# Attention in pairs: both copies of the turned probabilities made by ScalarE, the first between its two exponentials

## The chip, the cores and the metric

The kernel runs on one core of a Trainium2 chip. The metric is the device time of one execution in microseconds (us); the kernel before took 3123.44 us, the median of three runs (3118.12, 3123.44 and 3124.4).

The engines are named as the profile names them: PE is TensorE (PEld its weight loads), DVE VectorE, ACT ScalarE, POOL GpSimd, SP SyncE. Each works through its own list of instructions in order; semaphores hold one engine until another has come far enough.

## What is computed

Two transformer blocks over 512 tokens of width 1024. The first has a gated feed-forward part, a mixer with two attention branches and another feed-forward part; the second has a mixer with attention and retention, and a layer of 16384 experts. The change touches the three attentions alone. Cut to these, the reference is:

```python
def dilated_group(q, k, v, window, dilation):        # 3 groups x 4 heads, width 64
    offs = jnp.arange(window // dilation + 1) * dilation
    ...
    s = jnp.einsum('bqhe,bqnhe->bqhn', qb, kg).astype(jnp.float32) * scale
    s = jnp.where(valid[None, :, None, :], s, -jnp.inf)
    lse = jax.nn.logsumexp(s, axis=-1)
    p = jnp.exp(s - lse[..., None])
    o = jnp.einsum('bqhn,bqnhe->bqhe', p.astype(v.dtype), vg)

def dsa_branch(...):                                 # 8 heads, 128 keys chosen per query
    iscore = jnp.where(causal[None], iscore, -jnp.inf)
    _, sel = lax.top_k(iscore, topk)
    ...
    p = jax.nn.softmax(s, axis=-1)
    return jnp.einsum('bhqk,bqkr->bqhr', p.astype(c_kv.dtype), ckv_sel)

def mla_group(...):                                  # 8 heads, causal
    s = jnp.einsum('bqhd,bkhd->bhqk', qb, k).astype(jnp.float32)
    s = jnp.where(mask[None, None], s, -jnp.inf)
    p = jax.nn.softmax(s, axis=-1).astype(v.dtype)
    return jnp.einsum('bhqk,bkhd->bqhd', p, v)
```

## The kernel before

The program is a chain of stages, each a block in which every engine has its list, and each block ends in a join of all engines. Three of the blocks are made by one function, `stage_attention_pairs` (L1290): "dil" for the dilated branch, "dsa" for the branch with chosen keys, and "mla" in the second block of the model; their tiles carry these tags (`dil_prob`, `dsa_prob`, `mla_prob`). The last two come through `latent_pairs` (L2734).

An item is one head with 128 queries. Its scores are as wide as its keys: 768 columns in dil for all 16 items, and 128, 256, 384 and 512 columns in dsa and mla, eight items of each, in this order. Two items make a pair (numbers 2p and 2p+1). Step p of the loops does this on the engines:

- PE makes the scores of pair p (L1333), turns the probabilities of the first item of pair p−1 (L1341, transposes of 128 columns into the one buffer `turn_ps`), multiplies pair p−2's turned probabilities with the values (L1350) and turns the second item of pair p−1. Matrix products all show as L173. Since `turn_ps` exists once, each turn waits until the one before it is copied out (semaphore `prob_out`), and the scores of the next pair stand behind the second turn in PE's list.
- DVE takes the scores of both items of pair p out of PSUM with the bias added, and their smallest negative as the row's maximum (L1374; a read of the accumulator follows each). Then it copies the turned probabilities of pair p−1's first item from PSUM to `prob_t` (L1381). Then for each item of pair p it waits for the exponential, takes the reciprocal of the sum (L1385) and scales the probabilities by it (L1387).
- ACT makes the two exponentials of pair p with their sums (L1400, followed by a read of the accumulator), then the copy of pair p−1's second turned item (L1407), then two copies of finished values (L1411).

Where a call gives `beside`, DVE ends its step with work of another kind: rounds of the selection of the 128 best keys for dsa, each a MAX8 (L1477) and a MATCH_REPLACE8 (L1478) over one row of scores. In dil these are two rounds in steps 0, 2, 4, 6 and three in 1, 3, 5, 7; in dsa one round in each of the first twelve steps, over 512 columns; mla has none.

Of the kernel before, what the change touches and what calls it, by code (L numbers as in the profile page):

```python
# [23 lines left out]
ACT = mybir.ActivationFunctionType  # L24
# [1265 lines left out]
def stage_attention_pairs(nc, b, tag, items, width, scale, bias_in=None, beside=None):  # L1290

    N = len(items)
    NP = N // 2
    with ExitStack() as own:
        neg = own.enter_context(nc.sbuf_tensor(f"{tag}_neg", [P, 2, width], F32))
        prob = own.enter_context(nc.sbuf_tensor(f"{tag}_prob", [P, 4, width], F32))
        prob_t = own.enter_context(nc.sbuf_tensor(f"{tag}_prob_t", [P, 4, width], F32))
# [8 lines left out]
        prob_up = b.sem(f"{tag}_prob_turned")  # L1306
        prob_out = b.sem(f"{tag}_prob_t_out")
        values_up = b.sem(f"{tag}_pair_values_up")
        value_out = b.sem(f"{tag}_value_out")
        flat = b.ps[:, :, :].rearrange("p k n -> p (k n)")  # L1310
        size = [bias.shape[-1] for _p, bias, _v, _d in items]

        def turn_ps(n):
            return flat[:, 2048:2048 + size[n]]

        def score_ps(n):
            return flat[:, (n % 2) * 1024:(n % 2) * 1024 + size[n]]

        def value_ps(n):
            at = DV * (n % 2)  # L1320
            return b.ps[at:at + DV, 6 + n % 2, 0:P]

        with nc.Block() as block:
# [40 lines left out]
            @block.vector  # L1364
            def _(dve):
                if bias_in:
                    dve.wait_ge(bias_in, 16)
                for p in range(NP + 1):
                    for n in (2 * p, 2 * p + 1):
                        if p < NP:  # L1370
                            dve.wait_ge(scores_up, p + 1)
                            if n >= 2:
                                dve.wait_ge(exp_done, n - 1)
                            nc.vector.tensor_tensor_reduce(neg[:, n % 2, 0:size[n]], score_ps(n), items[n][1], -scale, 3e38,  # L1374
                                                           ALU.add, ALU.min, neg_max[:, n:n + 1]).then_inc(biased, 1)
                    if p >= 1:
                        n = 2 * p - 2
                        dve.wait_ge(prob_up, n + 1)
                        if p >= 3:
                            dve.wait_ge(values_up, p - 2)  # L1380
                        nc.vector.tensor_copy(prob_t[:, n % 4, 0:size[n]], turn_ps(n)).then_inc(prob_out, 1)  # L1381
                    for n in (2 * p, 2 * p + 1):
                        if p < NP:
                            dve.wait_ge(exp_done, n + 1)
                            nc.vector.reciprocal(inverse[:, n:n + 1], total[:, n:n + 1]).then_inc(inverted, 1)  # L1385
                            dve.wait_ge(inverted, n + 1)
                            nc.vector.tensor_scalar(prob[:, n % 4, 0:size[n]], prob[:, n % 4, 0:size[n]], inverse[:, n:n + 1], None,  # L1387
                                                    ALU.mult).then_inc(scaled, 1)
                    if beside and p < NP:
                        beside(dve, p)  # L1390

            @block.scalar
            def _(act):
                for p in range(NP + 2):
                    for n in (2 * p, 2 * p + 1):
                        if p < NP:
                            act.wait_ge(biased, n + 1)
                            if n >= 4:
                                act.wait_ge(prob_up, n - 3)
                            nc.scalar.activation(prob[:, n % 4, 0:size[n]], neg[:, n % 2, 0:size[n]], ACT.Exp, bias=neg_max[:, n:n + 1],  # L1400
                                                 scale=-1.0, accum_out=total[:, n:n + 1]).then_inc(exp_done, 1)
                    if 0 <= p - 1 < NP:
                        n = 2 * p - 1
                        act.wait_ge(prob_up, n + 1)
                        if p >= 3:
                            act.wait_ge(values_up, p - 2)
                        nc.scalar.activation(prob_t[:, n % 4, 0:size[n]], turn_ps(n), ACT.Copy).then_inc(prob_out, 1)  # L1407
                    if p >= 2:
                        for n in (2 * p - 4, 2 * p - 3):
                            act.wait_ge(values_up, p - 1)  # L1410
                            nc.scalar.activation(items[n][3], value_ps(n), ACT.Copy).then_inc(value_out, 1)  # L1411
# [1524 lines left out]
```

## Time and profile before

| what | us |
|---|---|
| median of three runs | 3123.44 |
| lowest and highest run | 3118.12, 3124.4 |
| span of the profiled execution | 3120.1 |
| PE busy in it | 2864.6 (92%) |
| DVE busy | 2048.4 (66%) |
| ACT busy | 1072.6 (34%) |
| POOL busy | 822.4 (26%) |

The span runs from the first to the last instruction of the one execution that was profiled; the page gives no other time of this execution. Busy shares are averages over all stages. A matrix product counts as busy while it is in the pipeline, so PE's share is not a share of its peak.

In timelines a row gives the start, the length, the engine, the line, the operation, what is written and what is read, and in brackets the idle time of this engine just before the row and what ended it; a row without brackets follows the row before it on its engine with almost no idle time. Neighbours on one engine overlap a little in these rows. The granted clock (PEclk) is a mean of TensorE's two levels, 1.2 and 2.4 GHz, over the stretch: 1.00 is the upper and 0.50 the lower.

### The profile page before, as it was taken

How to read it: one execution, taken by the hardware profiler on the slowest of the kernel's cores; microseconds unless marked ns; L12 is line 12 of the kernel's file. 1: busy time of each engine (PE TensorE's matmuls, PEld its weight loads, DVE VectorE, ACT ScalarE, POOL GpSimd, SP SyncE). 2: the span in 40 equal slices, each digit the busy share in tenths (PEclk: the TensorE clock that was granted, in tenths of full speed). 3: DMA queues.
4: the chain of work that ended last, by engine and by line, in shares of the span. 5: the costliest groups of instructions: out<-in, count | busy, mean ns of one | idle time of the engine just before them, and what ended most of it. 6: DMA issues, size and time to landing. Idle time of an engine off the chain costs nothing. (4 is left out here: it accounts for less than half of the span.)

```text
span 3120.1 us, 37658 instructions
## 1 busy us (share of the span) xinstructions
PE 2864.6 (92%) x14102; PEld 2419.0 (78%) x14102; DVE 2048.4 (66%) x3560; ACT 1072.6 (34%) x1575; POOL 822.4 (26%) x534
## 2 busy tenths in 40 slices
PE   4999997987789799997998789999999999999998
PEld 4788885875467688886865579999989999898776
DVE  6773855547852433334546359989689898898887
ACT  1321214224342422223224243555533333333333
POOL 0000000000001000000000134766777777776230
PEclk9999997988899899998998899999999999999999
DMA  7774731200023132331300123565798888888995
GB/s 277 244 254 149 243 121 68 92 26 16 21 68 102 54 108 94 95 94 54 103 9 11 64 88 128 183 193 181 244 346 329 318 332 329 305 335 312 349 347 195
DMA packets 298428, 536.70 MB, mean 172 GB/s; under 512 B 12600, under 2 KB 193180, under 8 KB 280476
## 3 DMA queue, kind: packets, MB, share of 16 engines
q1 hardware_dynamic: 211712, 375.07, 35.2%
q0 software_dynamic: 36864, 134.23, 11.9%
q10 hardware_dynamic: 49692, 25.28, 2.9%
q8 instruction: 99, 1.62, 0.2%
q14 instruction: 61, 0.50, 0.0%
HBM read 495.73 MB, written 38.80 MB: 171 GB/s over the span
## 5 line engine op out<-in xcount | busy, mean ns | idle before, releaser
L173 PE MATMUL ps<-query_h_hi,expert_u_hi 128*128 128x384 f32 (+1 forms) x1152 | 401.1, 348 | 3.2 <-ACT expert_u_hi L2298 2.3
L173 PE MATMUL ps<-query_h_lo,expert_u_hi 128*128 128x384 f32 (+1 forms) x1152 | 397.2, 345 | 0.0
L2037 POOL TENSOR_TENSOR expert_u_lo<-feat,expert_u_hi 128x1024 fp32r<-128x1024 f32 x142 | 349.4, 2462 | 126.5 <-ACT expert_u_hi L2298 125.1
L173 PE MATMUL ps<-expert_v_hi,expert_w_hi 128*128 128x512 f32 x768 | 303.0, 394 | 9.8 <-DVE expert_w_lo L2205 7.2
L173 PE MATMUL ps<-expert_v_hi,expert_w_lo 128*128 128x512 f32 x768 | 301.0, 392 | 0.0
L173 PE MATMUL ps<-expert_v_lo,expert_w_hi 128*128 128x512 f32 x768 | 300.9, 392 | 0.0
L173 PE MATMUL ps<-ffn_h_hi,ffn_w_hi 128*128 128x512 f32 x704 | 279.1, 396 | 7.2 <-DVE ffn_h_lo L636 5.5
L2210 DVE TENSOR_TENSOR expert_v_lo<-peer_s,expert_v_hi 128x1024 fp32r<-128x1024 f32 x128 | 204.1, 1594 | 122.2 <-ACT expert_v_hi L2306 121.1
L173 PE MATMUL ps<-ffn_h_hi,ffn_w_lo 128*128 128x512 f32 x704 | 276.6, 393 | 0.0
L173 PE MATMUL ps<-ffn_h_lo,ffn_w_hi 128*128 128x512 f32 x704 | 276.5, 393 | 0.0
L221 DVE TENSOR_TENSOR ffn_w_lo<-ffn_w_raw,ffn_w_hi 128x2048 fp32r<-128x2048 f32 x66 | 151.1, 2290 | 150.3 <-ACT ffn_w_hi L217 150.3
L173 PE MATMUL ps<-query_h_hi,expert_u_lo 128*128 128x384 f32 (+1 forms) x1152 | 230.0, 340 | 0.1
L173 PEld LDWEIGHTS ps<-query_h_hi,expert_u_hi 128*128 128x128 f32 x1152 | 218.8, 190 | 11.8 <-issue 3.9
L2320 ACT ACTIVATE tok<-ps 128x384 f32<-128x384 f32 x128 | 63.1, 493 | 471.4 <-PE ps L173 449.4
L173 PEld LDWEIGHTS ps<-query_h_lo,expert_u_hi 128*128 128x128 f32 x1152 | 218.6, 190 | 7.9
L173 PEld LDWEIGHTS ps<-query_h_hi,expert_u_lo 128*128 128x128 f32 x1152 | 203.4, 188 | 5.4 <-POOL expert_u_lo L2037 0.4
L217 ACT ACTIVATE ffn_w_hi<-ffn_w_raw 128x2048 fp32r<-128x2048 f32 x66 | 126.2, 1912 | 175.3 <-PE ps L173 155.3
L2306 ACT ACTIVATE expert_v_hi<-peer_s 128x1024 fp32r<-128x1024 f32 x128 | 135.0, 1054 | 146.8 <-PE ps L173 146.8
L173 PEld LDWEIGHTS ps<-expert_v_hi,expert_w_hi 128*128 128x128 f32 x768 | 144.4, 188 | 52.2 <-issue 23.9
L1055 POOL COPY idx_k<-latents 128x128 f32<-128x128 f32 x4 | 1.0, 286 | 667.5 <-SPq L1002 667.5
L173 PEld LDWEIGHTS ps<-expert_v_hi,expert_w_lo 128*128 128x128 f32 x768 | 144.5, 188 | 31.0
L2298 ACT ACTIVATE expert_u_hi<-feat 128x1024 fp32r<-128x1024 f32 x142 | 149.4, 1052 | 52.5 <-DMA feat<-in_expert_u_blocks 52.5
(452 smaller groups left out, 6273.6 us busy)
## 6 DMA issues: line engine op xcount, KB each, us to landing
feat<-in_expert_u_blocks SPq DMA_DIRECT2D x64, 1024.0 KB
peer_s<-in_expert_v_blocks SPq DMA_DIRECT2D x64, 1024.0 KB
gate_rows<-expert_gates SPq DMA_DIRECT2D x31, 768.0 KB
ffn_w_raw<-in_w_gate SPq DMA_DIRECT2D x44, 512.0 KB, 4.0
ffn_w_raw<-in_w_up SPq DMA_DIRECT2D x44, 512.0 KB, 5.2
ffn_w_raw<-in_w_down SPq DMA_DIRECT2D x22, 1024.0 KB, 4.9
gate_rows<-in_w_mod SPq DMA_DIRECT2D x18, 1024.0 KB, 6.4
in_w_raw<-in_w_in SPq DMA_DIRECT2D x16, 1024.0 KB, 5.1
```

The lines of the kernel that those rows point to most:

```text
L173: return nc.tensor.matmul(out, lhsT, rhs, start=start, stop=stop, skip_group_check=True)
L217: self.nc.scalar.activation(self.hi[:, j, 0:width], self.raw[:, j, 0:width], ACT.Copy).then_inc(self.hi_done, 1)
L221: self.nc.vector.tensor_tensor(self.lo[:, j, 0:width], self.raw[:, j, 0:width], self.hi[:, j, 0:width], ALU.subtract).then_inc(self.lo_don ...
L1055: nc.gpsimd.tensor_copy(dst, src)
L2037: nc.gpsimd.tensor_tensor(u_lo[:, n % 2, :, :], u_raw[:, n // 2 % 2, n % 2, :, :], u_hi[:, n % 2, :, :], ALU.subtract).then_inc(u_lo_done, 1)
L2210: nc.vector.tensor_tensor(v_lo[:, m % 2, :], v_raw[m // 2 % 2][:, m % 2, :], v_hi[:, m % 2, :], ALU.subtract).then_inc(v_lo_done, 1)
L2298: nc.scalar.activation(u_hi[:, n % 2, :, :].rearrange("p k c -> p (k c)"), u_raw[:, n // 2 % 2, n % 2, :, :].rearrange("p k c -> p (k c)") ...
L2306: nc.scalar.activation(v_hi[:, m % 2, :], v_raw[m // 2 % 2][:, m % 2, :], ACT.Copy).then_inc(v_hi_done, 1)
L2320: nc.scalar.activation(slots[a % NS], b.ps[:, 6 + a % 2, 0:TD], ACT.Gelu).then_inc(gelu_done, 1)
```

## The change

DVE no longer copies the first item's turned probabilities. ACT copies those of both items: the first between its two exponentials, the second behind the second exponential, in a small function `keep_turned`, with the same two waits as before (the item is turned; the values that last used this buffer are done). All other instructions and their order on each engine stay.

```diff
@@ -1373,12 +1373,6 @@
                             nc.vector.tensor_tensor_reduce(neg[:, n % 2, 0:size[n]], score_ps(n), items[n][1], -scale, 3e38,
                                                            ALU.add, ALU.min, neg_max[:, n:n + 1]).then_inc(biased, 1)
-                    if p >= 1:
-                        n = 2 * p - 2
-                        dve.wait_ge(prob_up, n + 1)
-                        if p >= 3:
-                            dve.wait_ge(values_up, p - 2)
-                        nc.vector.tensor_copy(prob_t[:, n % 4, 0:size[n]], turn_ps(n)).then_inc(prob_out, 1)
@@ -1391,6 +1385,13 @@
             @block.scalar
             def _(act):
+                def keep_turned(n):
+                    p = n // 2 + 1
+                    act.wait_ge(prob_up, n + 1)
+                    if p >= 3:
+                        act.wait_ge(values_up, p - 2)
+                    nc.scalar.activation(prob_t[:, n % 4, 0:size[n]], turn_ps(n), ACT.Copy).then_inc(prob_out, 1)
+
                 for p in range(NP + 2):
                     for n in (2 * p, 2 * p + 1):
                         if p < NP:
...
                             nc.scalar.activation(prob[:, n % 4, 0:size[n]], neg[:, n % 2, 0:size[n]], ACT.Exp, bias=neg_max[:, n:n + 1],
                                                  scale=-1.0, accum_out=total[:, n:n + 1]).then_inc(exp_done, 1)
-                    if 0 <= p - 1 < NP:
-                        n = 2 * p - 1
-                        act.wait_ge(prob_up, n + 1)
-                        if p >= 3:
-                            act.wait_ge(values_up, p - 2)
-                        nc.scalar.activation(prob_t[:, n % 4, 0:size[n]], turn_ps(n), ACT.Copy).then_inc(prob_out, 1)
+                        if 0 <= p - 1 < NP:
+                            keep_turned(n - 2)
```

On ACT, in mla, where the items go from 384 to 512 columns, the order before is (`mla_prob` the probabilities, `mla_prob_t` the turned ones, `tok` the finished values):

```order
L1400 ACTIVATE mla_prob,mla_total<-mla_neg,mla_neg_max 128x384 x2
L1407 ACTIVATE mla_prob_t<-ps 128x384
L1411 ACTIVATE tok<-ps 64x128 x2
L1400 ACTIVATE mla_prob,mla_total<-mla_neg,mla_neg_max 128x512 x2
L1407 ACTIVATE mla_prob_t<-ps 128x384
L1411 ACTIVATE tok<-ps 64x128 x2
```

and at the same place with the change, with its own line numbers:

```order
L1408 ACTIVATE tok<-ps 64x128 x2
L1401 ACTIVATE mla_prob,mla_total<-mla_neg,mla_neg_max 128x512
L1393 ACTIVATE mla_prob_t<-ps 128x384
L1401 ACTIVATE mla_prob,mla_total<-mla_neg,mla_neg_max 128x512
L1393 ACTIVATE mla_prob_t<-ps 128x384
L1408 ACTIVATE tok<-ps 64x128 x2
```

The two exponentials of a pair no longer follow each other; each is followed by a copy of the pair before. dil and dsa have the same order.

On DVE, at the end of dil, the last selection round, the last copy and the next stage's first work stand like this before:

```order
L1477 MAX idx_best<-tok 128x8
L1478 MATCH_REPLACE tok<-idx_best,tok 128x384
L1381 COPY dil_prob_t<-ps 128x768
L1323 UNCONDITIONAL_BRANCH
L1275 UNCONDITIONAL_BRANCH
```

and with the change:

```order
L1474 MAX idx_best<-tok 128x8
L1475 MATCH_REPLACE tok<-idx_best,tok 128x384
L1323 UNCONDITIONAL_BRANCH
L1275 UNCONDITIONAL_BRANCH
L1283 TENSOR_SCALAR lat_t<-ps,vec_cols 128x512 x2
```

The copy that stood behind the selection rounds of the last step is no longer in DVE's list; it stands on ACT, behind no selection.

## Rows read from the trace of the kernel before

**Rows 1.** Windows, the three stages: stretch, length, busy us (count) by engine, clock, DMA share, GB/s.

```profile
703.00:769.30 66.30, 51.66 (x384) 35.70 (x384) 51.96 (x133) 28.81 (x57) 0.00 (x0) 0.86 0.00 1
821.00:888.00 67.00, 48.54 (x304) 31.98 (x304) 53.75 (x182) 33.12 (x112) 0.00 (x0) 0.85 0.00 1
1669.00:1728.60 59.60, 48.18 (x304) 31.69 (x304) 36.69 (x145) 34.40 (x113) 0.00 (x0) 0.86 0.00 1
```

**Rows 2.** Timeline, mla, a pair of 512 columns.

```profile
1716.67 0.69 DVE L1381 COPY mla_prob_t<-ps 128x512 f32<-128x512 f32 x1
...
1716.89 0.71 ACT L1400 ACTIVATE mla_prob<-mla_neg,mla_neg_max 128x512 f32<-128x512 f32 x1
...
1717.50 0.63 PE L1341 MATMUL ps<-consts,mla_prob 128*128 128x128 f32 x4 [0.63 <-DVE mla_prob_t L1381]
```

**Rows 3.** Timeline, mla, a pair of 128 columns.

```profile
1674.58 0.29 DVE L1381 COPY mla_prob_t<-ps 128x128 f32<-128x128 f32 x1
...
1674.88 0.39 ACT L1400 ACTIVATE mla_prob<-mla_neg,mla_neg_max 128x128 f32<-128x128 f32 x1
```

**Rows 4.** Line L1407, ACT's copies: count, duration ns min/median/max, first and last start.

```profile
L1407 ACT ACTIVATE mla_prob_t<-ps x16: 277/438/597, 1673.3 to 1725.6; 128x128 f32<-128x128 f32 x4, 128x256 f32<-128x256 f32 x4, 128x384 f32<-128x384 f32 x4, 128x512 f32<-128x512 f32 x4
L1407 ACT ACTIVATE dil_prob_t<-ps x8: 810/811/813, 715.8 to 764.0; 128x768 f32<-128x768 f32 x8
```

**Rows 5.** Timeline, dsa, a 256-wide pair's beginning and a 384-wide pair.

```profile
842.36 0.42 DVE L1374 CUSTOM_DVE_ANT_0 dsa_neg<-ps,tok 128x256 f32<-128x256 f32 x1 [0.22 <-DVE tok L1478]
...
858.82 0.60 ACT L1400 ACTIVATE dsa_prob<-dsa_neg,dsa_neg_max 128x384 f32<-128x384 f32 x1
...
859.33 0.19 ACT L1400 ACTIVATION_READ_ACCUMULATOR dsa_prob<-dsa_neg,dsa_neg_max 128x1 f32 x1
...
859.56 0.16 DVE L1385 RECIPROCAL dsa_inverse<-dsa_total 128x1 f32<-128x1 f32 x1
...
861.60 0.56 DVE L1374 CUSTOM_DVE_ANT_0 dsa_neg<-ps,tok 128x384 f32<-128x384 f32 x1
```

**Rows 6.** Timeline, dil, a pair with three selection rounds.

```profile
725.97 0.96 DVE L1374 CUSTOM_DVE_ANT_0 dil_neg<-ps,dil_bias 128x768 f32<-128x768 f32 x1 [0.87 <-DVE tok L1478]
...
727.73 0.95 DVE L1381 COPY dil_prob_t<-ps 128x768 f32<-128x768 f32 x1
...
727.90 0.92 ACT L1400 ACTIVATE dil_prob<-dil_neg,dil_neg_max 128x768 f32<-128x768 f32 x1
...
728.73 0.19 ACT L1400 ACTIVATION_READ_ACCUMULATOR dil_prob<-dil_neg,dil_neg_max 128x1 f32 x1
...
729.32 0.15 DVE L1385 RECIPROCAL dil_inverse<-dil_total 128x1 f32<-128x1 f32 x1
...
733.00 0.96 DVE L1374 CUSTOM_DVE_ANT_0 dil_neg<-ps,dil_bias 128x768 f32<-128x768 f32 x1
```

**Rows 7.** Timeline, the end of dil.

```profile
759.62 1.53 PE L173 MATMUL ps<-dil_prob_t,dil_v 128*64 128x128 f32 x24
...
761.98 0.96 DVE L1381 COPY dil_prob_t<-ps 128x768 f32<-128x768 f32 x1
...
763.08 0.86 PE L1341 MATMUL ps<-consts,dil_prob 128*128 128x128 f32 x6 [1.93 <-DVE dil_prob_t L1381]
...
765.62 2.83 PE L173 MATMUL ps<-dil_prob_t,dil_v 128*64 128x128 f32 x24 [1.68 <-ACT tok L1411]
```

**Rows 8.** Timeline, PE in mla, pairs of 256 and 384 columns.

```profile
1683.98 0.66 PE L1341 MATMUL ps<-consts,mla_prob 128*128 128x128 f32 x2 [0.24 <-DVE mla_prob_t L1381]
1684.43 1.91 PE L173 MATMUL ps<-mla_k_t,mla_q_t 96*128 96x256 f32 x4
...
1688.24 1.31 PE L173 MATMUL ps<-mla_k_t,mla_q_t 96*128 96x256 f32 x4
...
1691.08 1.46 PE L173 MATMUL ps<-mla_k_t,mla_q_t 96*128 96x384 f32 x4
```

**Rows 9.** Line L1400, ACT's table loads in all three stages: duration ns, first and last start.

```profile
L1400 ACT ACT_TABLE_LOAD  x2: 1283/1283/1283, 703.1 to 1669.3; - x2
```

## The prediction, made before the changed kernel was run

> **What bounds the kernel now.** I read the page first: TensorE (PE) is busy for 92% of the span, but the three stages that the change touches last only 66.3, 67.0 and 59.6 us, 193 of 3120 us, and there PE is busy for 72 to 81% [rows 1]. Each of them ends in a join of all engines, so what a stage loses or gains is lost or gained in full. I then read the timeline of one pair in each stage, to see which wait ends last.
>
> In the last causal stage (mla) it is one chain through four engines. For a 512-wide pair VectorE (DVE) makes two biased scores and, right behind them, copies the first turned probabilities at 1716.67 for 0.69 us. PE begins the second turn at 1717.50, which is 0.14 us after that copy's end, and behind this turn, in PE's order, stand the scores of the next pair, on which DVE then waits [rows 2]. So the **end of the first copy** sets when the next pair begins; ScalarE (ACT) has slack.
>
> In the selected stage (dsa) eleven of the first twelve pairs to which the copy belongs carry a round of selection on DVE, and there DVE is the bound: the next pair begins at 861.60 with no idle time ahead of it. Inside, DVE's second reciprocal at 859.56 follows the read of ACT's second sum, 859.33 plus 0.19 = 859.52, by 0.04 us [rows 5]. So DVE is held by the **end of the second exponential**.
>
> In the dilated stage (dil) both limits stand close together: a pair with two selection rounds leaves DVE 0.87 us idle before 725.97, one with three leaves none before 733.00 [rows 6].
>
> **The change, part by part.** (a) DVE loses 40 copies: 8 in dil, 16 each in dsa and mla. (b) ACT gains them between its two exponentials: the first copy starts where the second exponential started, and the second exponential starts later by the copy's length less the overlap of neighbours on ACT, about 0.10 us (858.82 plus 0.60 is 859.42, while the read behind it starts at 859.33 [rows 5]). ACT's copies last 0.28 us at 128 columns, 0.60 at 512 and 0.81 at 768 [rows 4]; between 128 and 512 I go along a straight line, 0.38 and 0.49. (c) PE's order does not change, no DMA moves, nothing is recomputed.
>
> *mla.* At 512 columns DVE's copy ended at 1716.67 + 0.69 = 1717.36. ACT's would begin at 1716.89 and end at 1717.49: **0.13 us later** [rows 2, 4]. At 128 columns DVE ended at 1674.58 + 0.29 = 1674.87, ACT would run from 1674.88 to 1675.16: **0.29 us later** [rows 3, 4]. For 256 and 384 I take 0.24 and 0.19, on the line between these. The first pair has no copy, so 3 × 0.29 + 4 × 0.24 + 4 × 0.19 + 4 × 0.13 = **+3.1 us**. The second exponential is later too, but its product is needed only after the next pair's scores, which last 1.46 us at 384 columns [rows 8]: cover enough, nothing is added.
>
> *dsa.* Where DVE is the bound, the copy that leaves it is worth nothing as long as the second reciprocal waits for ACT, and that wait grows by the copy's place on ACT: 0.18, 0.28 and 0.39 us. Pairs two to five copy 128 columns, six to nine 256, ten to twelve 384: 4 × 0.18 + 4 × 0.28 + 3 × 0.39 = 3.0 us; the last four, without selection, go as in mla, 4 × 0.13 = 0.5. That is 3.5 us; it is the upper end. In two of the 256-wide pairs DVE waited for PE as well (0.22 us before 842.36 [rows 5]), which hides a part; the lower end is mla's 3.1. I take **+3.4 us**, near the upper end because most pairs show no such wait.
>
> *dil.* The chain to the second turn is a draw: DVE's copy ended at 727.73 + 0.95 = 728.68, ACT's would run from 727.90 for 0.81 to 728.71 [rows 4, 6]. But the second exponential moves by 0.71: its sum is read at 728.73 + 0.19 + 0.71 = 729.63, so the reciprocal, at 729.32 now, goes to 729.67, 0.35 us later. Pairs with two rounds hide that in their 0.87 us; the second, fourth and sixth, with three rounds and no idle time, pass it on: 3 × 0.35 = +1.05 us. The end goes the other way. There DVE copies pair eight's first probabilities only after three selection rounds, at 761.98, and PE's last turn waits for it until 763.08, 1.93 us idle [rows 7]. On ACT that copy waits for no selection; the turn can follow the values of 759.62 + 1.53 = 761.15, with the delay so far 762.20: 0.88 us earlier than now. The values behind it took 2.83 us against 1.53 for the same 24 products just before [rows 7]: the clock had dropped to its lower level after that wait of 1.93 us. With the wait gone I expect 1.53, another 1.30 saved. So dil gives **−0.9 to −2.2 us**; I take −2.2, since the products right before the missing wait ran at the full rate.
>
> **Sum:** −2.2 + 3.4 + 3.1 = **+4.3 us**. The profiled span of 3120.1 becomes 3124.4. The page gives that execution no time of its own outside its span; the median of the three runs, 3123.44, lies 3.3 us above the span, so I add the difference to the median: **3127.7 us**, 0.14% slower. A measurement of this kernel can tell about 0.2%, 6.2 us, from no change, so the forecast itself is "no difference", with a lean to slower. With the ends of the terms (−0.9 to −2.2; 3.1 to 3.5; in mla 2.7 to 3.5, if each of the fifteen steps is off by some 0.03) its own range is +3.6 to +6.1, or 3127 to 3129.5; two us more either way for the spread of the runs of before, 3118 to 3124.
>
> **Where a rule of the Trainium skill stands against the row.** ACT's copy of 512 columns out of PSUM takes 0.60 us and DVE's 0.69; at 768 it is 0.81 against 0.95 [rows 2, 4, 6]. The Trainium skill, in "VectorE: DVE Perf Modes", section Specifications, says that ScalarE sits closer to PSUM and VectorE closer to SBUF; by it the move is a plain gain, since each copy shrinks. The rows bear out the shorter copy, but the copy also starts 0.22 us later (1716.89 for 1716.67), and a start is what the rule says nothing of. By the rule the sum would be that of rival three.
>
> **Rivals.**
> 1. *The low clock lasts longer: slower.* Both later stages begin at TensorE's lower level; in mla, scores of 256 columns take 1.91 us there. The turn at 1683.98 still waited 0.24 us for DVE's copy, from there PE had no gap, and the next scores took 1.31 us: the clock was back at its upper level, and held it while 384 columns took 1.46 [rows 8]. With the copy 0.24 us later the gapless stretch may not come until the 384-wide pairs. This decides: whether a gap remains in the low-clock pairs of 256. The Trainium skill, "TensorE: Matmul & The Clock Gate", section "Part 1: The HAM clock gate", says that throttled is the default and that sustained activity releases it; the rows agree, and no run here shows how little of a gap is enough. Price, an estimate: at half the clock 384 columns take some 2.8 us instead of 1.46; for two pairs that is 2.7 us in mla, and in dsa, where DVE's selection round runs beside it, about half, 1.35. Then +4.3 + 4.0 = +8.3, **3131.7 us**. For it: the 0.24 us by which the copy comes later is as long as the gap that still stood there. Against: values of later pairs are longer and may close it. Chance 0.27.
> 2. *DVE's relief is what counts: faster.* If the second exponential were not what holds DVE in dsa, its eleven pairs would lose DVE's copies, 0.29 us at 128 columns [rows 3] and 0.42 and 0.55 on the line to 0.69 at 512 [rows 2]: 4 × 0.29 + 4 × 0.42 + 3 × 0.55 = 4.5 us. So −2.2 − 4.5 + 3.1 = −3.6, **3119.8 us**. It would need the reciprocal of 859.56 to stand a copy's length behind the sum's read; it stands 0.04 behind [rows 5]. Chance 0.05.
> 3. *The copy only gets shorter.* If its start did not matter, 40 copies would save 8 × 0.14 + 8 × 0.09 + 16 × 0.05 + 8 × 0.01 = 2.7 us and the end of dil 2.2: −4.9, **3118.5 us**. Against it: the start is seen to matter in [rows 2, 3]. Chance 0.05.
> 4. *Table loads.* If each of the 40 added changes from exponential to copy and back cost two loads of 1.28 us, 102 us would be added. But these stages change between both already and show two loads in all [rows 9]. Chance under 0.01.
>
> **How the numbers follow.** The forecast has 0.60, the rest of 0.03 is for the clock falling otherwise in later stages. Above +6.2 us lie 0.09 of the forecast (spread of the runs), 0.25 of rival one, 0.02 of the rest: slower 0.36. Below −6.2 us lie parts of rivals two and three and of the rest: faster 0.04. Within: 0.60. The range takes in the forecast with its spread and most of rival one, and leaves out rivals two and three: 3122.5 to 3133.
>
> **What would show it.** In mla the next pair's scores come 0.13 us later at 512 columns and 0.29 at 128, with the second turn 0.14 us behind ACT's copy; in dsa at 384 columns the second reciprocal comes 0.39 us later and DVE still has no idle time before the next pair; in dil only three-round pairs grow, and the last turn waits for no selection. I am wrong if mla does not get longer, if the DVE-bound pairs of dsa get shorter, or if the time is off by more than 3 us in stages that the change does not touch.

## The result, and the profile after

The changed kernel took **3133.50 us** (median of four runs, 3132.44 to 3134.41), the kernel before 3121.88 us in four runs on the same chip. The ratio is 1.004, with a 95% interval of 1.0028 to 1.0051: some 11.6 us slower. The forecast was 3127.7 us, its range ended at 3133.0. The profiled execution took 3133.38 us with a span of 3131.2 us, 11.1 us more than the span before.

The windows of the same three stages after the change, laid around dsa's and mla's first and last scores as those of [rows 1] are, and for dil likewise from the first score to just ahead of the next stage's turns (columns as there):

```profile
704.50:769.00 64.50, 51.03 (x384) 35.16 (x384) 46.24 (x125) 35.05 (x65) 0.00 (x0) 0.87 0.00 1
819.14:892.75 73.61, 52.62 (x304) 33.79 (x304) 49.13 (x166) 39.81 (x128) 0.00 (x0) 0.79 0.00 1
1673.87:1738.45 64.58, 48.92 (x304) 32.09 (x304) 32.18 (x130) 40.95 (x129) 0.00 (x0) 0.84 0.00 1
```

dil got shorter, 64.50 us for 66.30; dsa grew from 67.00 to 73.61 us and mla from 59.60 to 64.58. ACT's busy time grows with the added copies. In dsa and mla the granted clock is a little lower than before, 0.79 and 0.84 for 0.85 and 0.86.

Counted from VectorE's first score of a stage to its first score of the next, the 11.1 us are: 1.5 ahead of dil (first score at 706.38 before, 707.86 after), −3.3 from dil to dsa (822.36 and 820.50), 6.7 from dsa to mla (1670.10 and 1674.97), 6.2 from there to the end. So the signs are as forecast, and the stretches that begin with dsa and mla cost twice the forecast. From first to last score alone dsa grew by 6.6 us and mla by 5.0. The 1.5 us ahead of dil lie before any changed instruction.

The timeline of two 128-wide steps of mla, ACT alone, shows what was not forecast. It answers to [rows 3].

```profile
1679.95 0.19 ACT L1401 ACTIVATION_READ_ACCUMULATOR mla_prob<-mla_neg,mla_neg_max 128x1 f32 x1
...
1680.04 0.26 ACT L1393 ACTIVATE mla_prob_t<-ps 128x128 f32<-128x128 f32 x1
...
1680.93 0.28 ACT L1393 ACTIVATE mla_prob_t<-ps 128x128 f32<-128x128 f32 x1 [0.24 <-PE ps L1341]
...
1681.10 0.56 ACT L1408 ACTIVATE tok<-ps 64x128 f32<-64x128 f32 x2
...
1682.42 0.19 ACT L1401 ACTIVATION_READ_ACCUMULATOR mla_prob<-mla_neg,mla_neg_max 128x1 f32 x1
...
1682.63 0.28 ACT L1393 ACTIVATE mla_prob_t<-ps 128x128 f32<-128x128 f32 x1
```

In the third step the first copy starts 0.09 us after the start of the sum's read (1679.95, 1680.04), as the second exponential did before and as the forecast took it. In the fourth it starts 0.21 us after it (1682.42, 1682.63), 0.02 us after the read's end, and lasts 0.28 instead of 0.26: its end is **0.14 us later**. In all three stages the second and third steps show 0.09 or 0.10 us, every step from the fourth on 0.20 to 0.22, whatever the width. These steps are the first with a copy of finished values ahead of them on ACT (1681.10).

A 512-wide step of mla, to be read beside [rows 2]:

```profile
1721.71 0.19 ACT L1401 ACTIVATION_READ_ACCUMULATOR mla_prob<-mla_neg,mla_neg_max 128x1 f32 x1
...
1721.92 0.60 ACT L1393 ACTIVATE mla_prob_t<-ps 128x512 f32<-128x512 f32 x1
...
1722.66 0.63 PE L1341 MATMUL ps<-consts,mla_prob 128*128 128x128 f32 x4 [1.11 <-DVE mla_prob L1381]
```

PE's second turn begins at 1722.66, 0.14 us after the end of ACT's copy (1721.92 + 0.60), and the next scores stand behind it, as read before. The profile names VectorE as what ended PE's wait, but the first copy is what this turn waits for; the scaling that it names belongs to the next pair's turn.

A 384-wide pair of dsa, beside [rows 5]:

```profile
860.03 0.18 ACT L1401 ACTIVATION_READ_ACCUMULATOR dsa_prob<-dsa_neg,dsa_neg_max 128x1 f32 x1
...
860.24 0.49 ACT L1393 ACTIVATE dsa_prob_t<-ps 128x384 f32<-128x384 f32 x1
...
860.63 0.61 ACT L1401 ACTIVATE dsa_prob<-dsa_neg,dsa_neg_max 128x384 f32<-128x384 f32 x1
...
861.14 0.19 ACT L1401 ACTIVATION_READ_ACCUMULATOR dsa_prob<-dsa_neg,dsa_neg_max 128x1 f32 x1
...
861.36 0.16 DVE L1379 RECIPROCAL dsa_inverse<-dsa_total 128x1 f32<-128x1 f32 x1 [0.49 <-ACT dsa_prob L1401]
...
863.41 0.56 DVE L1374 CUSTOM_DVE_ANT_0 dsa_neg<-ps,tok 128x384 f32<-128x384 f32 x1
```

The second reciprocal (861.36) still follows the read of the second sum by 0.03 us, and the next pair (863.41) begins with no idle time: DVE is held by the second exponential, as forecast, only by 0.12 us more.

The end of dil, beside [rows 7]:

```profile
762.55 1.53 PE L173 MATMUL ps<-dil_prob_t,dil_v 128*64 128x128 f32 x24
...
764.01 0.87 PE L1341 MATMUL ps<-consts,dil_prob 128*128 128x128 f32 x6
...
766.57 1.53 PE L173 MATMUL ps<-dil_prob_t,dil_v 128*64 128x128 f32 x24 [1.68 <-ACT tok L1408]
...
769.25 2.38 PE L1264 MATMUL ps<-consts,latents 128*128 128x128 f32 x20 [1.15 <-PEq L1323]
...
773.43 6.39 PE L173 MATMUL ps<-uq_w,lat_t 128*128 128x384 f32 x19 [1.80 <-DMA uq_w<-in_w_uq]
```

The last turn (764.01) follows the values before it with no wait for a selection, and the values behind it take 1.53 us, not 2.83. The next stage's turns take 2.38 us; before they took 4.50, at the lower level of the clock. But PE then waits 1.80 us for a DMA of weights, so part of this gain is given back at once.

Last, TensorE's clock. PE in dsa, where the items go from 384 to 512 columns, and in mla at the end of the 256-wide pairs (beside [rows 8]):

```profile
865.73 1.88 PE L173 MATMUL ps<-dsa_k_t,dsa_q_t 96*128 96x512 f32 x4
...
870.57 0.52 PE L1341 MATMUL ps<-consts,dsa_prob 128*128 128x128 f32 x3 [1.82 <-ACT dsa_prob_t L1393]
...
870.93 3.53 PE L173 MATMUL ps<-dsa_k_t,dsa_q_t 96*128 96x512 f32 x4
```

```profile
1690.58 0.66 PE L1341 MATMUL ps<-consts,mla_prob 128*128 128x128 f32 x2 [0.61 <-ACT mla_prob_t L1393]
...
1693.30 1.12 PE L173 MATMUL ps<-mla_prob_t,mla_v 128*64 128x128 f32 x8
...
1694.60 0.66 PE L1341 MATMUL ps<-consts,mla_prob 128*128 128x128 f32 x2 [0.18 <-ACT mla_prob_t L1393]
...
1695.06 1.91 PE L173 MATMUL ps<-mla_k_t,mla_q_t 96*128 96x256 f32 x4
...
1698.88 1.46 PE L173 MATMUL ps<-mla_k_t,mla_q_t 96*128 96x384 f32 x4
```

In dsa the scores of 512 columns take 1.88 us, and 5.2 us later, behind a wait of 1.82 us, 3.53: the clock fell again to its lower level within the stage. In mla 256 columns still take 1.91 us at 1695.06, and gaps of 0.61 and 0.18 us stood before the two turns ahead of them (1690.58, 1694.60). These are the fourth and last scores of 256 columns; only the 384-wide scores (1698.88) come at the upper level. Before, the clock rose while the fourth scores of 256 columns ran (1.31 us at 1688.24, in [rows 8]; at the upper level they take 1.03, in E11 below).

### The profile page after: what moved, and what is told of

It is laid out like the page before. It is cut to its first block and busy times, and to the rows that moved or that the text cites. A ratio compares the mean times of both kernels' runs of the same rounds, so it can differ in the third digit from the quotient of the medians.

```text
span 3131.2 us, 37659 instructions
## 1 busy us (share of the span) xinstructions
PE 2866.7 (92%) x14102; PEld 2417.6 (77%) x14102; DVE 2032.9 (65%) x3520; ACT 1092.7 (35%) x1615; POOL 815.9 (26%) x534
```

## The experiments

The theory after the result: the forecast's mechanism holds, and on top of it the first copy is late from the fourth step on, by some cause on ACT, and the lower clock lasts longer. The first rival: the mechanism itself was priced too low. The runs ask first where the time comes from, then why the copy is late. Where a kernel ran once, its trace is the evidence and not its time.

**E1 and E2: the copy's second wait.** From the fourth step on the copy waits for two semaphores, before that for one. E1 leaves the second out (the order of the engines keeps the buffer safe), E2 gives a second wait, long met, to the early steps too.

```diff
 E1
-                    if p >= 3:
-                        act.wait_ge(values_up, p - 2)
 E2
-                    if p >= 3:
-                        act.wait_ge(values_up, p - 2)
+                    act.wait_ge(values_up, p - 2) if p >= 3 else act.wait_ge(scores_up, 1)
```

> The changed kernel, with the second wait of ScalarE's copies (for the values that last read the buffer) taken away; PE's own order keeps the buffer safe, since a turn stands behind those values in its list. Theory (second wait): from step 3 on the first copy starts 0.11 to 0.13 us late because it carries two waits; 31 pairs on the path at 0.12 are 3.7 us, so about 3129.8 us against 3133.5 with the change, and the copies of step 3 and later start 0.1 us before the end of the sum's read, as those of steps 1 and 2 do. Rival (place): the late start comes from the exponential ahead of it; nothing moves, 3133.5 us. If a longer gapless stretch of PE also brings back the clock, up to 2 us more.

> The changed kernel, with a second wait, for something long done, also on the copies of steps 1 and 2, which carry one. Theory (second wait): the first copy of these steps starts behind the end of the sum's read instead of 0.1 us before it; mla's second and third pair grow from 2.47 to about 2.59 us. Rival (the values of the buffer are really late, or the widths matter): they stay at 2.47.

E1 took 3133.32 us against 3122.24 (six and sixteen runs; ratio 1.0034, interval 1.0021 to 1.0046), and its late steps are as late as before:

```profile
1722.65 0.19 ACT L1399 ACTIVATION_READ_ACCUMULATOR mla_prob<-mla_neg,mla_neg_max 128x1 f32 x1
...
1722.86 0.60 ACT L1391 ACTIVATE mla_prob_t<-ps 128x512 f32<-128x512 f32 x1
```

E2 took 3131.22 us in one run; its second and third steps stay early (0.09 to 0.10 us) with two waits. The number of waits is not the cause.

**E3 and E5: the place on ACT.** E3 puts the first copy ahead of the first exponential, where ACT waits for DVE; E5 puts both copies behind the second exponential.

```diff
 E3, in ACT's step p
+                    if 0 <= p - 1 < NP:
+                        keep_turned(2 * p - 2)
                     for n in (2 * p, 2 * p + 1):
...
-                        if 0 <= p - 1 < NP:
-                            keep_turned(n - 2)
+                    if 0 <= p - 1 < NP:
+                        keep_turned(2 * p - 1)
 E5
-                        if 0 <= p - 1 < NP:
-                            keep_turned(n - 2)
+                    if 0 <= p - 1 < NP:
+                        keep_turned(2 * p - 2)
+                        keep_turned(2 * p - 1)
```

> The changed kernel, with the first copy ahead of the first exponential instead of between the two. Theory (place): the copy can start when its turn is done, before the scores are biased or 0.4 us after; the second turn no longer waits for it and PE is the bound in mla (512 columns: 0.53 + 1.03 + 0.46 + 1.72 = 3.74 us a pair for 4.45 before), dsa keeps its pairs with selection (3.17 and 3.99 us) and gains in its last four, dil gains 0.8 us in pairs with two rounds and its end. About -7.5, -3 and -4.7 us against the kernel before: 3107, and not above 3113. Rival (ScalarE is what holds the stages): the exponentials come later by the copy's length and the time stays near 3130.

> The changed kernel with both copies of turned probabilities behind the second exponential instead of the first between the two. Theory (the place on ScalarE sets the price: each copy that ends later holds the second turn and the next pair's scores by as much): the first copy ends later by the second exponential and its overlap, 0.3 us at 128 columns, 0.6 at 512 and 0.8 at 768, for 31 pairs of dsa and mla that are bound by it and part of dil: about 15 us more than the changed kernel, 3148 us, at least 3142. Rival (the place does not matter, ScalarE's sum of work does): within 3 us of the changed kernel, 3130.5 to 3136.5.

E3 took **3102.89 us**, ratio 0.9936 to the kernel before (0.9923 to 0.995): faster than both. E5 took 3159.28 us, ratio 1.0112 (1.0095 to 1.0129). PE and ACT in mla, E3 first, in a pair of 512 columns, then E5, in a pair of 512 columns whose step turns items of 384:

```profile
1696.16 0.60 PE L1341 MATMUL ps<-consts,mla_prob 128*128 128x128 f32 x4
...
1696.80 0.60 ACT L1393 ACTIVATE mla_prob_t<-ps 128x512 f32<-128x512 f32 x1 [0.63 <-PE ps L1341]
...
1697.29 0.71 ACT L1403 ACTIVATE mla_prob<-mla_neg,mla_neg_max 128x512 f32<-128x512 f32 x1
...
1697.71 0.66 PE L1341 MATMUL ps<-consts,mla_prob 128*128 128x128 f32 x4
...
1698.21 1.88 PE L173 MATMUL ps<-mla_k_t,mla_q_t 96*128 96x512 f32 x4
```

```profile
1739.01 0.49 ACT L1393 ACTIVATE mla_prob_t<-ps 128x384 f32<-128x384 f32 x1
...
1739.65 0.52 PE L1341 MATMUL ps<-consts,mla_prob 128*128 128x128 f32 x3 [1.82 <-ACT mla_prob_t L1393]
```

In E3 the copy (1696.80) runs before the exponential (1697.29), and the second turn (1697.71) has no idle time ahead of it: PE is the bound there, and the last three pairs take 3.39, 3.57 and 3.77 us where before they took 4.20, 4.44 and 4.45. In E5 the turn waits 1.82 us for ACT's copy. The place of the copy sets the price. E5 lost more than expected. The lower clock lasts longer there: in mla, which begins at 1686 us, the granted clock is 0.51 up to 1728.

**E4: the end of dil alone.** The kernel before, with only the last step's copy moved to ACT, in all three stages.

```diff
-                    if p >= 1:
+                    if 1 <= p < NP:
 in VectorE's list, and in ScalarE's
-                    if 0 <= p - 1 < NP:
-                        n = 2 * p - 1
+                    for n in ((2 * p - 1,) if 1 <= p < NP else (2 * p - 2, 2 * p - 1) if p == NP else ()):
```

> The kernel before, with only the very last first copy of each stage (step NP, where no exponential is left) given to ScalarE. Theory: dil's end no longer waits for three rounds of selection, its last turn comes 1.9 us earlier and the values behind it take 1.53 instead of 2.83 us; dsa and mla do not move. About -3.2 us: 3118.7 for 3121.9. Rival (the next stage waits for a transfer or the clock instead): within 1 us of the kernel before.

It took 3116.87 us against 3122.24 (11 and 16 runs), ratio 0.9982 (0.9973 to 0.9991). From dil's first score to dsa's it saves 4.1 us (111.84 for 115.98), and dsa and mla keep their length (from first to last score 56.89 and 49.68 us; before 56.79 and 49.79). This part of the change is a gain, in this trace a larger one than the 3.2 us expected.

**E6: an idle copy between the exponentials.** The kernel before with one more copy on ACT that nobody needs.

```diff
+        spare = own.enter_context(nc.sbuf_tensor(f"{tag}_spare", [P, width], F32))
...
+                            if p >= 1 and n == 2 * p:
+                                nc.scalar.activation(spare[:, 0:size[n - 2]], b.consts[:, 0:size[n - 2]], ACT.Copy)
```

> The kernel before with one more copy on ScalarE between the two exponentials, as wide as the first turned item, from a constant tile in SBUF to a spare tile that nothing reads; VectorE keeps its copy of the turned probabilities. Theory (what costs in dsa and in the three-round pairs of dil is the second exponential that is held back): dsa +3.0 us, dil +1.0, mla 0 to 0.5, about 3126 us; if the filler too starts 0.21 us after the read's start from the fourth pair's step on, 1.5 us more, 3127.5. Rival (only the later end of the first copy costs, or VectorE's relief is missing from the sum): dsa within 0.5 us of before, about 3122 us. The filler waits for nothing and reads no PSUM: if it starts late too, neither the copy's waits nor its source is the cause; if it starts 0.10 us after the read's start in all steps, one of them is.

3127.07 us against 3122.3 (10 and 13 runs), ratio 1.0016 (1.0006 to 1.0025). mla keeps its length (49.67 us). In dsa ten of the pairs two to twelve grow by 2.5 us together, where 3.0 were expected of all eleven, 2.6 of these ten. The one left out, the tenth pair, grew by 1.24, and the scores of 384 columns that PE makes then run at the lower level of the clock, 2.77 us for 1.46:

```profile
860.51 2.77 PE L173 MATMUL ps<-dsa_k_t,dsa_q_t 96*128 96x384 f32 x4
```

dil grows by 1.4 from first to last score. And this copy is never late:

```profile
1681.69 0.19 ACT L1401 ACTIVATION_READ_ACCUMULATOR mla_prob<-mla_neg,mla_neg_max 128x1 f32 x1
...
1681.78 0.29 ACT L1404 ACTIVATE mla_spare<-consts 128x128 f32<-128x128 f32 x1
...
1682.27 0.18 ACT L1401 ACTIVATION_READ_ACCUMULATOR mla_prob<-mla_neg,mla_neg_max 128x1 f32 x1
...
1682.48 0.28 ACT L1410 ACTIVATE mla_prob_t<-ps 128x128 f32<-128x128 f32 x1
```

In the fourth step it starts 0.09 us after the read (1681.78), copies of values ahead of it or not. The copy of turned probabilities behind the second read, in the same step, is 0.21 us behind (1682.48).

**E7: the copies of values on VectorE.**

```diff
 VectorE, at the end of step p, ahead of the selection (ScalarE loses the same lines and its last step, VectorE gains that step)
+                    if p >= 2:
+                        for n in (2 * p - 4, 2 * p - 3):
+                            dve.wait_ge(values_up, p - 1)
+                            nc.vector.tensor_copy(items[n][3], value_ps(n)).then_inc(value_out, 1)
```

> The changed kernel with the copies of the finished values moved from ScalarE to VectorE, to the end of VectorE's step ahead of the selection. Question: why does ScalarE's first copy start 0.21 us after the start of the sum's read from the fourth pair's step on, and 0.10 us after it in the two steps before? Those two steps are the ones with no copies of values ahead of them on ScalarE. Theory (these copies are the cause): with none on ScalarE the first copy starts 0.10 us after the read's start in every step, and the late pairs of mla lose about 0.12 us of their growth. Rival (something else that begins at the fourth step, such as the reuse of buffers): it still starts 0.21 us after it. The time is no test here: VectorE gains two copies of 64 x 128 a pair, at 0.25 to 0.3 us each by the 128-column copy of before, which lengthen its pairs with selection by about 0.5 us each, 16 to 20 of them, 8 to 10 us: about 3138 to 3143 us.

The first copy starts 0.09 to 0.10 us after the read in every step of all three stages, and mla's 512-wide pairs take 4.56 us, 0.14 less than the changed kernel's 4.70. So the late starts need the copies of values on ACT. The run took 3131.22 us, less than expected: from first to last score dil and dsa are 2.6 and 3.2 us longer than in the changed kernel, where 8 to 10 were expected, and mla is 2.6 shorter, which the expectation had left out.

**E8 and E9: the source or the wait.** E6 again; in E8 the idle copy reads 128 columns of the pair's first scores out of PSUM, in E9 it waits for the first turn.

```diff
 E8 (and TensorE's next scores wait for exp_done instead of biased)
+                                nc.scalar.activation(spare[:, 0:P], score_ps(n)[:, 0:P], ACT.Copy)
 E9
+                                act.wait_ge(prob_up, n - 1)
+                                nc.scalar.activation(spare[:, 0:size[n - 2]], b.consts[:, 0:size[n - 2]], ACT.Copy)
```

> The kernel before with the idle copy between ScalarE's exponentials again, but 128 columns always and out of PSUM: it reads the scores of the pair's first item, which VectorE has finished with, and TensorE's next scores wait for the pair's exponentials so that they do not write over them. The copy itself waits for nothing. It asks why the copy of turned probabilities starts 0.21 us after the sum's read from the fourth pair's step on, where the idle copy out of SBUF started 0.09 us after it in all steps. Theory (a copy out of PSUM starts late once copies of values stand in ScalarE's list): 0.09 to 0.10 us in the second and third pair's steps, about 0.21 us from the fourth on. Rival (the wait for TensorE does it, not the source): 0.09 to 0.10 us in all steps. The time is no test, since the scores wait for more: about 3122 to 3135 us.

> The kernel before with the idle copy from a constant tile in SBUF between ScalarE's exponentials, now with the wait for the first turn that the copy of turned probabilities has, which is long met when ScalarE comes to it. Theory (the source in PSUM makes the copy late): the idle copy starts 0.09 to 0.10 us after the start of the sum's read in all steps, and the time is that of the idle copy without the wait, 3124 to 3130 us. Rival (the wait for TensorE makes it late, once copies of values stand in ScalarE's list): about 0.21 us from the fourth pair's step on, in dsa about 1.5 us more.

3134.30 and 3125.03 us, one run each. Two timelines of ACT in mla, E8 and then E9:

```profile
1710.99 0.18 ACT L1401 ACTIVATION_READ_ACCUMULATOR mla_prob<-mla_neg,mla_neg_max 128x1 f32 x1
...
1711.20 0.28 ACT L1404 ACTIVATE mla_spare<-ps 128x128 f32<-128x128 f32 x1
```

```profile
1711.62 0.19 ACT L1401 ACTIVATION_READ_ACCUMULATOR mla_prob<-mla_neg,mla_neg_max 128x1 f32 x1
...
1711.72 0.51 ACT L1405 ACTIVATE mla_spare<-consts 128x384 f32<-128x384 f32 x1
```

Out of PSUM and with no wait of its own the idle copy is late in every step from the fourth on (1710.99 to 1711.20); out of SBUF, with the wait, in none. The source in PSUM is needed, the wait is not.

**E10 to E12: what about the copies of values.** E10 puts them ahead of the second copy, so that a copy of 128 partitions is the last out of PSUM before the next step. E11 exchanges the two: the second item's, on partitions 64 to 127, comes first. E12 exchanges their PSUM banks and keeps the order.

```diff
 E10, in ACT's loop over n, ahead of the copy (the lines behind the loop go)
+                        if p >= 2 and n == 2 * p + 1:
+                            for m in (2 * p - 4, 2 * p - 3):
+                                act.wait_ge(values_up, p - 1)
+                                nc.scalar.activation(items[m][3], value_ps(m), ACT.Copy).then_inc(value_out, 1)
 E11
-                        for n in (2 * p - 4, 2 * p - 3):
+                        for n in (2 * p - 3, 2 * p - 4):
 E12
-            return b.ps[at:at + DV, 6 + n % 2, 0:P]
+            return b.ps[at:at + DV, 7 - n % 2, 0:P]
```

> The changed kernel with the two copies of finished values put ahead of the second copy of turned probabilities instead of behind it, so that the last thing ScalarE read out of PSUM ahead of the next pair's first copy is a copy of 128 partitions, not one of 64. In the runs so far every copy out of PSUM that stands directly behind a sum's read started 0.09 to 0.10 us after that read when ScalarE's last copy out of PSUM had 128 partitions, and 0.21 us when it had been a copy of values, of 64. Theory (the copy out of PSUM before it decides): the first copy starts 0.09 to 0.10 us after the read in all steps, and the second copy, now behind a copy of values, has no read just ahead; the 31 late pairs give back 0.12 us each, 3.7 us, 3129.8 us, since the second copy, 0.3 us later than now, is awaited only after the next pair's scores. Rival (copies of values anywhere in the step make it late): 0.21 us from the fourth pair's step on, 3133.5 us.

> The changed kernel with the two copies of finished values in the other order, that of the second item (partitions 64 to 127) first and that of the first item (partitions 0 to 63) last. Theory (the narrower shape of the copy out of PSUM before it makes the first copy late): still 0.21 us after the read's start from the fourth pair's step on, about 3131 to 3135 us. Rival (that the last such copy begins at partition 64, not at 0, makes it late): 0.09 to 0.10 us in all steps, about 3130 us.

> The changed kernel with the two value buffers in each other's PSUM bank: the first item's values (partitions 0 to 63) in bank 7, the second item's (partitions 64 to 127) in bank 6; the order of all instructions is that of the changed kernel, the second item's copy last. In the run with the two copies in the other order the first copy was never late; there the last copy of values began at partition 0, and also came from the other bank. Theory (the partition at which ScalarE's last copy out of PSUM began decides): 0.21 us after the read's start from the fourth pair's step on, as in the changed kernel, and about 3131 to 3135 us. Rival (its bank decides): 0.09 to 0.10 us in all steps, and about 3127 us.

E10 took 3126.48 us against 3119.60 (11 and 15 runs), ratio 1.0015 (1.0006 to 1.0025), below the changed kernel's interval and 3.3 us under what was expected; E11 3127.42 us and E12 3134.19 us, one run each. ACT in E11 and in E12, mla at 512 columns:

```profile
1721.71 0.60 ACT L1393 ACTIVATE mla_prob_t<-ps 128x512 f32<-128x512 f32 x1
...
1722.33 0.57 ACT L1408 ACTIVATE tok<-ps 64x128 f32<-64x128 f32 x2
...
1724.79 0.18 ACT L1401 ACTIVATION_READ_ACCUMULATOR mla_prob<-mla_neg,mla_neg_max 128x1 f32 x1
...
1724.89 0.58 ACT L1393 ACTIVATE mla_prob_t<-ps 128x512 f32<-128x512 f32 x1
```

```profile
1724.46 0.19 ACT L1401 ACTIVATION_READ_ACCUMULATOR mla_prob<-mla_neg,mla_neg_max 128x1 f32 x1
...
1724.67 0.60 ACT L1393 ACTIVATE mla_prob_t<-ps 128x512 f32<-128x512 f32 x1
```

In E10 and E11 no step is late (1724.79 to 1724.89), in E12 all from the fourth on are (0.21 us). E11's own theory, the narrower shape, fell: the last copy of values there has 64 partitions as well, but begins at partition 0. E12 excludes the bank. What decides is the **partition at which ACT's last copy out of PSUM began**:

| run | ACT's last copy out of PSUM before the first copy begins at | first copy after the start of the read, us |
|---|---|---|
| changed kernel, steps two and three | partition 0 | 0.09 to 0.10 |
| changed kernel, E1, E2, E12, from step four | 64 | 0.20 to 0.22 |
| E7, E10, E11, all steps | 0 | 0.09 to 0.10 |
| E8, idle copy out of PSUM, from step four | 64 | 0.20 to 0.22 |
| E6, E9, idle copy out of SBUF, from step four | 64 | 0.09 to 0.10 |

Two more copies fit. In E5 the copy behind the second exponential starts 0.09 us after that exponential's read in steps two and three, 0.21 from the fourth on. In E8 the copy behind the second exponential comes after the idle copy out of partition 0, and in steps four and five of mla it starts 0.09 us after the read.

## Why the prediction was wrong, point by point

**The bounds** were read rightly. E5 and E3 show that the place of the first copy sets mla's pairs, E6 that a held second exponential alone makes dsa longer, by what was reckoned, where DVE is the bound.

**The step that failed** is the one by which part (b) placed the copy: "the first copy starts where the second exponential started". That was taken from an exponential, which reads SBUF. The copy reads PSUM from partition 0, behind a copy of values that read it from partition 64, and from the fourth step on it starts 0.12 and ends 0.14 us later than in the two steps before. E11 is the same kernel without this. From its trace to that of the changed kernel the step from one pair's scores to the next grows by 0.13 to 0.15 us in 11 of 12 pairs of mla, 9 of 12 of dsa and the last four of dil. For all 28 pairs that is 28 × 0.14 = **3.9 us**. The kernel before has the same two copies of values in this order and showed no loss, because there the copy on ACT waited for its turn anyway.

**mla, +3.1:** without the late copies the size was right. In E11 against before a pair grows by 0.27, 0.27 and 0.28 us at 128 columns (forecast 0.29), 0.22 to 0.25 at 256 (0.24), 0.17 to 0.19 at 384 (0.19) and 0.12 to 0.15 at 512 (0.13). The forecast took the width from a step's scores, but the copy is of the pair before, so the first pair of each width grows a little more than the others. One 256-wide pair, the seventh, is 0.40 shorter, as the clock rose earlier. From first to last score mla grows by 2.2 us.

**dsa, +3.4:** in E11 it grows by 3.1 us from first to last score, a pair with 384 columns copied by 0.37 (forecast 0.39). In the changed kernel it grew by 6.6.

**dil, −2.2:** three-round pairs grew by 0.33 to 0.34 us in E11 (forecast 0.35), 0.47 in the changed kernel for the fourth and sixth. The fifth, with two rounds, got 0.35 us shorter in E11, which the forecast did not have. The turn and the values at the end came as forecast. The term left out the next stage, whose 4.50 us of turns became 2.38, less what the DMA took back: from dil's first score to dsa's the changed kernel saves 3.3 us, E11 3.6 and E4 4.1.

**Rival one, the clock,** came about in mla, but not from the forecast's own 0.24 us. With those alone (E7, E10, E11) the seventh pair takes 2.79 to 2.96 us, less than the 3.20 before; with the late copies (changed kernel, E1, E2, E12) it takes 4.02 or 4.03. The 1.31 us that the rival read as the upper level were scores during which the clock rose; at the upper level they take 1.03. PE in E11 at the same place:

```profile
1686.62 0.66 PE L1341 MATMUL ps<-consts,mla_prob 128*128 128x128 f32 x2 [0.47 <-ACT mla_prob_t L1393]
...
1689.35 1.03 PE L173 MATMUL ps<-mla_prob_t,mla_v 128*64 128x128 f32 x8
...
1690.51 0.41 PE L1341 MATMUL ps<-consts,mla_prob 128*128 128x128 f32 x2
...
1690.75 1.03 PE L173 MATMUL ps<-mla_k_t,mla_q_t 96*128 96x256 f32 x4
```

The gap ahead of the first turn is 0.47 us, 0.61 in the changed kernel; that is the late copy's 0.14. The values at 1689.35 take 1.03 us, where those at 1693.30 took 1.12, and the scores at 1690.75 take 1.03 instead of 1.91: here the clock rose during the values (granted clock 0.61 from 1689.30 to 1690.40, 1.00 behind it), there one pair later. That costs 4.03 − 2.79 − 0.14 = 1.1 us. The rival had made it hang on the gap at the next turn; the two runs differ in that gap by little (0.18 us, and none that is listed), so which gap decided isn't shown. In dsa the clock fell again in the profile of the changed kernel, and one pair took 6.13 us where E11's took 4.34: 1.65 us beside the late copy. Which pair it hits differs: 4.97 and 6.17 us for the eighth and the thirteenth in E1, 4.97 and 4.49 in E2, 4.97 and 5.39 in E12, against 3.84 and 4.34 in E11. Nor does it take late copies: in E6, whose idle copy is never late, the tenth pair takes 5.23 us for 3.99, and in E7 two scores of 384 columns take 2.76 and 2.77. So the rival's price of 4.0 us was near, 2.8 here (1.1 in mla for 2.7, 1.7 in dsa for 1.35). In mla the trigger was another, the late copies; in dsa it is open.

**The sum.** From dil's first score to dsa's, and from first to last score in dsa and in mla, the changed kernel's trace gives −3.34 + 6.61 + 4.98 = 8.25 us (8.7 to 10.2 in E1, E2 and E12, which have the late copies too), E11's −3.61 + 3.08 + 2.20 = 1.67. The 6.6 us between them are nearly the 3.9 of late copies and the 2.8 of clock. The other 2.8 of the changed kernel's 11.1 us lie outside these stretches, where the traces of all runs spread from 2894.9 to 2902.8 us (2897.6 before, 2900.4 after), so they are not shown to come from the change. By time, the kernel without late copies costs 1.0015 times the time before (E10), 4.7 us with an interval of 1.9 to 7.8; the forecast was 4.3. That the two are so close is in part luck: in the same three stretches E11 has 1.7 us and E10 4.4, and 3.3 of E11's 5.0 us of span lie outside them.

**Rivals two to four** did not come: DVE's relief gains nothing in dsa, the start of the copy counts, and the three stages still show two table loads.

## What to carry to other kernels

When work moves to another engine, price its start there, not only its length: behind which instruction it stands, what that one reads, and what the engine last read out of the same memory. The best place for a copy is where its engine waits anyway: one position further ahead the same edit gained 0.6% (E3), here it lost 0.4%, and one further behind 1.1%. Where one engine copies tiles out of PSUM from two starting partitions in turn, let the one come last that begins where the copy on the critical path begins, here partition 0: the exchange of two copies (E11) took all of the late starts away.

## What was not expected of the hardware

ScalarE overlaps an instruction with the one before by 0.09 to 0.10 us, but not when it reads PSUM from partition 0 and its last read of PSUM began at partition 64, or the other way round: then it starts 0.02 us after the end of all before it. The exponential and the read of its sum in between do not change that, nor does the exponential's output, which begins at partition 0. In E11 the rule shows itself at the other end as well: the copy of values from partition 64 starts at 1722.33, 0.02 us after the end of the copy ahead of it (1721.71 + 0.60), where in the changed kernel the one from partition 0 begins before that end (in the 128-wide step above, 1680.93 + 0.28 = 1681.21 against 1681.10). The Trainium skill, "VectorE: DVE Perf Modes", section "Two Vector instructions with no wait between them", states such a rule, as a model, for VectorE: an instruction whose input starts in another group of 32 partitions than the last input from the same memory begins only when all before it are finished, and the read of an accumulator counts as an instruction of its own. The runs here show it for ScalarE, between partitions 0 and 64. By that rule, carried over to ScalarE, the copy would have stood behind the read's 0.19 us and not 0.09 after its start: an estimate from these rows gives 0.10 of each late copy's 0.14 us, 2.8 of the 3.9. Why the hardware does so, and whether other pairs of partitions do the same, was not tried. Nor is it settled what makes the clock fall in one pair of dsa or the other: runs with equally late copies differ in it, and E6 and E7 have it without them.
